# Ten expert weight units in a ring, and the output projection as three passes over split parts

**Profiler page.** How to read it: one execution, slowest core, us unless ns; L and a number is a source line. 1 busy time by engine, 2 the same in 40 slices (tenths; PEclk the granted TensorE clock), 3 DMA queues, 4 the chain that set the end, 5 groups by cost and what they waited for, 6 DMA issues and landing times.

```text
span 833.8 us, 11348 instructions
## 1 busy us (share of the span) xinstructions
PE 739.0 (89%) x4690; PEld 525.3 (63%) x4690; DVE 316.5 (38%) x640; ACT 284.0 (34%) x505; POOL 71.8 (9%) x102
## 2 busy tenths in 40 slices
PE   2999999998898998999889998999987796967993
PEld 2877777965687887879744466555554353533783
DVE  3333342556455565673411172211211111124556
ACT  5422334147483755654402020110100000124364
POOL 0000010044010100000000001111111100000000
PEclk9999999999999999999989998999998988997997
DMA  8233241110000000002191792999999999986002
GB/s 284 99 101 101 75 129 53 50 53 25 1 1 2 1 2 1 1 5 98 64 392 56 315 377 87 411 420 418 421 420 421 419 420 422 415 362 253 1 26 75
DMA packets 41445, 151.61 MB, mean 182 GB/s; under 512 B 5936, under 2 KB 19888, under 8 KB 28336
## 3 DMA queue, kind: packets, MB, share of 16 engines
q1 hardware_dynamic: 36784, 142.39, 43.3%
q0 software_dynamic: 4608, 8.46, 2.7%
HBM read 146.67 MB, written 12.62 MB: 191 GB/s over the span
## 4 chain that ended last, share of the span: by engine, by line
PE 61%; DMA 16%; DVE 8%; ACT 7%; issue 4%; SPq 3%; DVEq 0%; POOL 0%; ACTq 0%; POOLq 0%
PE psum L1479 11%; DMA arena<-w_in 11%; PE psum L1736 8%; PE psum L1648 7%; PE psum L1592 4%; PE psum L1752 3%; DMA arena<-p_in 3%; PE psum L1475 3%; PE psum L1549 2%; PE psum L1816 2%; PE psum L1601 2%; PE psum L1801 2%; SPq L601 2%; PE psum L1678 2%; ACT L780 1%
## 5 line engine op out<-in xcount | busy, mean ns | idle before, releaser
L1736 PE MATMUL psum<-arena 128*64 128x256 f32 x1024 | 123.4, 403 | 23.1 <-DMA arena<-w_in 22.0
L1479 PE MATMUL psum<-parts 128*128 128x512 f32 x528 | 126.3, 399 | 3.5 <-DVE parts L1125 2.2
L1736 PEld LDWEIGHTS psum<-arena 128*64 128x64 f32 x1024 | 77.8, 146 | 73.6 <-DMA arena<-w_in 29.0
L1479 PEld LDWEIGHTS psum<-parts 128*128 128x128 f32 x528 | 99.8, 190 | 29.0 <-issue 8.4
L971 ACT ACTIVATE arena<-psum,arena 128x256 f32<-128x256 f32 x16 | 7.6, 473 | 170.4 <-PE psum L1736 170.4
L1752 PE MATMUL psum<-arena 128*64 128x512 f32 x256 | 58.5, 599 | 7.6 <-ACT arena L973 7.6
L1648 PE MATMUL psum<-arena 128*128 128x512 f32 x128 | 58.6, 611 | 4.8 <-DMA arena<-w_out_in 4.8
L1322 DVE SCALAR_TENSOR_TENSOR arena<-psum,arena 128x256 f32<-128x256 f32 x16 | 7.7, 484 | 142.1 <-ACT arena L971 142.1
L1198 DVE COPY_PREDICATED arena<-arena,psum 128x512 f32<-128x512 uint32 x40 | 29.3, 733 | 63.4 <-PE psum L1601 54.5
L1120 DVE TENSOR_TENSOR parts<-arena,parts 128x2048 fp32r<-128x2048 f32 x13 | 29.8, 2293 | 61.7 <-ACT parts L843 61.7
L1592 PE MATMUL psum<-arena 128*128 128x128 f32 x320 | 43.0, 278 | 6.0 <-ACT arena L906 3.1
(11 more groups left out here) (246 smaller groups left out, 1038.8 us busy)
## 6 DMA issues: line engine op xcount, KB each, us to landing
arena<-w_in SPq DMA_DIRECT2D x64, 1024.0 KB, 24.1
arena<-w2e_in SPq DMA_DIRECT2D x32, 1024.0 KB, 25.7
arena<-w_in_in SPq DMA_DIRECT2D x13, 1024.0 KB, 5.7
arena<-w_out_in SPq DMA_DIRECT2D x2, 2048.0 KB, 8.3
arena<-gate_w_in SPq DMA_DIRECT2D x4, 1024.0 KB, 21.8
arena<-y_rows SPq DMA_DIRECT2D x8, 512.0 KB, 6.7
arena<-x_in SPq DMA_DIRECT2D x4, 512.0 KB, 4.9
arena<-bias_in SPq DMA_DIRECT2D x8, 256.0 KB, 2.9
```

The costliest lines, as they stand in the source:

```text
L1479: ins = pe.matmul(zb, w[:, n % 2, k, c:c + P], h[:, k, :], start=first, stop=last)
L1736: ins = pe.matmul(bank(2 + s)[64 * e:64 * e + 64, m * DE:(m + 1) * DE], x_slot_t[s][:, k, 64 * e:64 * e + 64], sb[w][:, e, k, :], start=(k ...
```

**Timings so far.**

- median of 3 runs: 837.08 us (836.54 to 837.36)
- the profiled execution, its own time: 835.57 us
- its span: 833.8 us
- PE, DVE, ACT, POOL busy: 739.0, 316.5, 284.0, 71.8 us
- DMA from 583.7 to 754.9 us: share 0.98, 404 GB/s

**Computes.**

```python
h += concat(rwkv_out, attn_out) @ w_out        # 512 tokens, 1024 x 1024, float32
h += HierMoE(RMSNorm(h))                       # 32 experts, top-2 in the best group, 1024 -> 256 -> 1024
h += sigmoid(RMSNorm(h) @ Wg + bg) * (p @ Wp)
# rwkv_out: 8 heads x 64, delta-rule scan, GroupNorm per head, bonus, gate
# expert e:  (silu(t @ w1[e]) * (t @ w3[e]) * combine[e]) @ w2[e]
```

**Change tried.** The memory for expert weights becomes a ring of ten 2 MB units in place of three sets of three; unit `3 * i + m` is matrix `m` of pair `i`, and each up product waits for its own matrix. The tenth unit takes the memory of the residual rows `h_res` once they lie in DRAM, and the rows are read back late in the expert stage. Rows of the RWKV preparation get memory of their own for each pair, so that `w_out` is loaded after the first pair. GpSimd splits `w_out` and seven of the eight rows of `y` into a high float32r part and a low part; VectorE splits the last row. Each projection product becomes three float32r matmuls: high by high, high by low, low by high. Waits and buffer names elsewhere follow from this and are cut.

```diff
+        def part_at(kib, n):
+
+            base = [start for start, _ in arena if start <= kib][-1]
+            first = int((kib - base) * 256)
+            return parts[base][:, first:first + n]
...
+        ar_dec = [grid(b, NT, 2, P) for b in (160, 44, 8, 44)]
+
+        def prep_rows(kib):
+
+            return [grid(kib, T)] + [grid(kib - 152, T)] * (NP - 1)
+
+        b_inc, k_inc, b_end, k_end, sgw, iclr, cum, cum_x, dec, cum_e, kkn, knorm = (
+            prep_rows(kib) for kib in (170, 172, 174, 164, 180, 182, 184, 186, 188, 190, 192, 194))
...
+        w_out_lo = part_at(160, KD * D).rearrange("p (k n) -> p k n", k=KD)
+        w_out_hi = part_at(0, KD * D).rearrange("p (k n) -> p k n", k=KD)
+        y_hi_rows = [part_at(60 + 2 * q, T) for q in range(NP)] + [part_at(b, T) for b in (192, 194, 158, 68)]
+        y_lo_rows = [part_at(60 + 2 * (8 + q), T) for q in range(NP)] + [part_at(196 + 2 * q, T) for q in range(NP)]
...
-        NSET = 3
-        w1_sb = [grid(b, 2, KD, DE) for b in (0, 104, 152)]
-        w3_sb = [grid(b, 2, KD, DE) for b in (16, 120, 168)]
-        w2_sb = [grid(b, 2, KE, D) for b in (32, 136, 60)]
+        UNIT_HOME = (120, 136, 152, 168, 60, 0, 16, 32, 88, 104)
+        NUNIT = len(UNIT_HOME)
+
+        def unit(i, m):
+
+            return grid(UNIT_HOME[(3 * i + m) % NUNIT], 2, *((KD, DE), (KD, DE), (KE, D))[m])
...
+        def unit_loaded(eng, i, m):
+
+            turn, home = divmod(3 * i + m, NUNIT)
+            eng.wait_ge(unit_in[home], UNIT_BASE[home] + 32 * (turn + 1))
...
+        SPLIT_ORDER = ("y4", "y5", "y6", "y7", "y0", "y1", "w4", "w5", "w6", "w7", "w0", "w1", "w2", "y2", "w3")
...
             w_out_v = a["w_out"].rearrange("(k p) n -> p k n", p=P)
-            sp.wait_ge(unit_in_used, NP)
+            sp.wait_ge(unit_in_used, 1)
+            sp.wait_ge(prep_out, 1)
+            sp.wait_ge(rp_ready, 1)
+            sp.dma_start(w_out[:, 4:8, :], w_out_v[:, 4:8, :]).then_inc(w_out_in[1], 16)
+            sp.dma_start(w_out[:, 0:4, :], w_out_v[:, 0:4, :]).then_inc(w_out_in[0], 16)
             sp.wait_ge(prep_out, NP)
-            sp.dma_start(w_out[:, 0:4, :], w_out_v[:, 0:4, :]).then_inc(w_out_in[0], 16)
-            sp.wait_ge(rp_ready, NP)
-            sp.dma_start(w_out[:, 4:8, :], w_out_v[:, 4:8, :]).then_inc(w_out_in[1], 16)
             sp.dma_start(router_w, a["router_w"].rearrange("(p k) n -> p k n", k=KD)).then_inc(router_in, 16)
             sp.dma_start(router_b, a["router_b"].to_broadcast([P, NG + NE])).then_inc(router_in, 16)
             sp.wait_ge(y0_mm, NP)
             sp.dma_start(h_res, a["x"].rearrange("(n p) d -> p n d", p=P)).then_inc(res_in, 16)
 
-            def load_up(i, matrices=((w1_sb, "w1"), (w3_sb, "w3"))):
-
-                for sb, w in matrices:
-                    for e in range(2):
-                        src = a[w].rearrange("e (p k) f -> e p (k f)", k=KD)
-                        sp.dma_start(sb[i % NSET][:, e].rearrange("p k f -> p (k f)"), src[i + e * NPAIR]).then_inc(w13_in[i % NSET], 16)
-
-            def load_down(i):
-
+            def load(u):
+
+                i, m = divmod(u, 3)
                 for e in range(2):
-                    src = a["w2e"].rearrange("e (p k) f -> e p (k f)", k=KE)
-                    sp.dma_start(w2_sb[i % NSET][:, e].rearrange("p k f -> p (k f)"), src[i + e * NPAIR]).then_inc(w2e_in[i % NSET], 16)
-
-            sp.wait_ge(prep_mm, 5 * NP)
-            load_up(0)
-            load_down(0)
+                    src = a[("w1", "w3", "w2e")[m]].rearrange("e (p k) f -> e p (k f)", k=(KD, KD, KE)[m])
+                    sp.dma_start(unit(i, m)[:, e].rearrange("p k f -> p (k f)"), src[i + e * NPAIR]).then_inc(unit_in[u % NUNIT], 16)
+
+            sp.wait_ge(q_mm, 2 * NP)
+            sp.wait_ge(rp_ready, NP)
+            for u in (0, 9, 7):
+                load(u)
             sp.wait_ge(yr_ready, NP)
-            load_up(1)
-            load_down(1)
+            load(1)
             for t in range(NT):
                 sp.wait_ge(h_ready, 2 * t + 2)
                 sp.dma_start(token_rows[t * P:(t + 1) * P, 0:D], h_res[:, t, :]).then_inc(rows_out, 16)
             sp.wait_ge(op_mm, 2 * NT)
-            load_up(2)
+            for u in (2, 3):
+                load(u)
             sp.wait_ge(rs2_ready, 2)
             sp.dma_start(token_rows.rearrange("(n p) d -> p n d", p=P)[:, :, D:XW], rs2_wide).then_inc(rows_out, 16)
-            load_down(2)
-
-            for i in range(NPAIR - NSET):
-                for m, sb, w in ((0, w1_sb, "w1"), (1, w3_sb, "w3")):
+            for u in (4, 5, 6):
+                load(u)
+            sp.wait_ge(rows_out, 16 * (NT + 1))
+            sp.wait_ge(route_mm, 1)
+            sp.wait_ge(ss2_done, NT)
+            load(8)
+
+            for u in range(NUNIT, 3 * NPAIR):
+                i, m = divmod(u - NUNIT, 3)
+                if m < 2:
                     sp.wait_ge(up_mm, 2 * i + m + 1)
-                    load_up(i + NSET, ((sb, w),))
-                sp.wait_ge(down_mm, 2 * i + 2)
-                load_down(i + NSET)
+                else:
+                    sp.wait_ge(down_mm, 2 * i + 2)
+                load(u)
+            sp.wait_ge(down_mm, 2 * (NPAIR - 3))
+            sp.dma_start(h_res, token_rows.rearrange("(n p) d -> p n d", p=P)[:, :, 0:D]).then_inc(res_in, 16)
             sp.wait_ge(up_mm, 2 * NPAIR - 2)
...
+            def split_y(row):
+
+                src = z[:, 8 + row, :] if row < NP else y_att[:, row - NP, :]
+                chain(copy(y_hi_rows[row], src))
+                pool.tensor_tensor(y_lo_rows[row], src, y_hi_rows[row].bitcast(F32), ALU.subtract).then_inc(split_ready, 1)
+
+            def split_w(row):
+
+                chain(copy(w_out_hi[:, row, :], w_out[:, row, :]))
+                pool.tensor_tensor(w_out_lo[:, row, :], w_out[:, row, :], w_out_hi[:, row, :].bitcast(F32), ALU.subtract).then_inc(split_ready, 1)
+
             for p in range(NP):
                 for s in range(2):
                     if p:
@@ -729,6 +759,27 @@
                     copy(mats(t_inv_t)(s), ident.unsqueeze(1).to_broadcast([P, 4, P])).then_inc(eye_ready, 1)
                     pool.wait_ge(eye_ready, 2 * p + s + 1)
                 slot(1, p + 1 if p + 1 < NP else None)
+                if p == 0:
+                    pool.wait_ge(unit_in_used, 1)
+                    pool.wait_ge(att_y, NP)
+                    for row in (4, 5, 6):
+                        split_y(row)
+                if p == 1:
+                    pool.wait_ge(yr_ready, 1)
+                    split_y(7)
+                    split_y(0)
+                if p == 2:
+                    pool.wait_ge(yr_ready, 2)
+                    split_y(1)
+                if p == 3:
+                    pool.wait_ge(unit_in_used, NP)
+                    for half in (1, 0):
+                        pool.wait_ge(w_out_in[half], 16)
+                    for row in (4, 5, 6, 7, 0, 1, 2):
+                        split_w(row)
+                    pool.wait_ge(yr_ready, 3)
+                    split_y(2)
+                    split_w(3)
...
-                        dve.tensor_tensor(z[:, 8 + q, :], y_buf, z[:, q, :], ALU.mult).then_inc(yr_ready, 1)
+                        ins = dve.tensor_tensor(z[:, 8 + q, :], y_buf, z[:, q, :], ALU.mult)
+                        if q == NP - 1:
+                            chain(ins)
+                            chain(dve.tensor_copy(y_hi_rows[q], z[:, 8 + q, :]))
+                            ins = dve.tensor_tensor(y_lo_rows[q], z[:, 8 + q, :], y_hi_rows[q].bitcast(F32), ALU.subtract)
+                        ins.then_inc(yr_ready, 1)
...
                 t, n = o // 2, o % 2
-                src = z[:, 8 + k, :] if k < NP else y_att[:, k - NP, :]
-                return pe.matmul(bank(o), src[:, t * P:(t + 1) * P], w_out[:, k, n * 512:(n + 1) * 512], start=start, stop=stop)
-
-            pe.wait_ge(w_out_in[1], 16)
+                hi, lo = (rows[k][:, t * P:(t + 1) * P] for rows in (y_hi_rows, y_lo_rows))
+                w_hi, w_lo = (w[:, k, n * 512:(n + 1) * 512] for w in (w_out_hi, w_out_lo))
+                for x, (y, w) in enumerate(((hi, w_hi), (hi, w_lo), (lo, w_hi))):
+                    ins = pe.matmul(bank(o), y, w, start=(start and x == 0), stop=(stop and x == 2))
+                return ins
+
+            def split_done(what):
+
+                pe.wait_ge(split_ready, SPLIT_ORDER.index(what) + 1)
+
             pe.wait_ge(q_ready, 2 * NP)
             pe.wait_ge(rp_ready, NP)
             pe.wait_ge(y0_ready, NP)
@@ -1660,14 +1724,16 @@
                 slot(k, NP - 1, None)
                 until = min(len(products), done + (3 if k < 7 else 10))
                 for o, row in products[done:until]:
-                    if row == 0 and o == 0:
-                        pe.wait_ge(w_out_in[0], 16)
+                    if o == 0:
+                        split_done(f"y{row}")
+                        split_done(f"w{row}")
```

(62 more changed lines are left out.)

38 lines of the change are left out of this document (14 added, 24 removed).

**Predicted.** TensorE was taken to bound the output projection and full DMA queues the expert stage, which ends when p lands. Savings of 3.6 and 10 us, losses of 1 and 1: 837 - 13.6 + 2 = 825.5 us; predicted 825, range 816 to 833.

**Outcome.** Faster: a run takes 0.68% less time than it did.

| | before | after |
|---|---|---|
| median | 836.74 us (834.0 to 838.8, 7 runs) | 830.62 us (828.1 to 834.7, 7 runs) |
| the profiled execution, its span | 833.8 us | 828.5 us |
| ratio to before | 1 | 0.9932, 95% interval 0.9913 to 0.9952 |

The kernel became 0.68% faster, 5.7 us by the ratio (the medians differ by 6.1 us), where 12 us were forecast. The time lies in the stated range, but the gain is less than half of what the text expected.

A forecast was written before the change was run, and what follows sets the result against it.

The forecast's parts named there:

- two side effects: GpSimd's splitting around the last RWKV pair and more loads ahead of the first gather, each forecast to lose 1 us.
- Two float32 matmuls 0.86 us a product, three float32r passes 0.70 us: 10 us saved.: In the output projection, 64 products each save 0.16 us when three float32r matmuls replace two float32 ones: 10 us.
- The early load of w_out saves 3.6 us, not the 7.75 us of the wait.: Before the projection, the 7.75 us wait ends, but 2.99 us of matmuls and their evacuation remain: 3.6 us saved.
- GpSimd's splitting fits beside the last pair and costs 1 us.: Eight w_out rows take 32 us beside about 38 us before the projection; 1 us added for late rows and pair delays.
- the way to a slower kernel: GpSimd splits at half the assumed speed, slowing VectorE in every pair; projection 15 us late, 839 us; slower given 0.06.
- The first gather loses 1 us to the loads ahead of it.: At the expert stage, more loads queue ahead of the first gather: 1 us lost.
- The tenth unit takes 5 us out of the bound stretch and the read back of the residual rows puts 5 us in.: In the DMA-bound expert stage, the unit removes 2 MB, 5 us; the read back adds 2 MB ahead of p: no gain.
- Finer waits of the up products help nothing where the queues bind.: In the expert stage, the finer waits help only an engine that is not the bound: nothing gained.

The follow-up runs named there:

- The three edits: Against the changed kernel: w_out split behind the last pair's first state copy, units 6 and 8 loaded behind two gathers, residual rows read behind p; 820.34 us, ratio 0.9813.

**Why the prediction got the direction and missed the size.**

The kernel took 0.9932 of the time before, 5.7 us less (medians 836.7 and 830.6 us), where 12 were forecast. **The main cause of the gain is the output projection in three float32r passes**: with the float32 products put back alone, and the splitting with them gone, the kernel took 839.05 us, ratio 1.0042, 9.2 us more than the changed kernel. **The main cause of the shortfall is that two side effects were priced at 1 us each and cost 4.6 and 3.2 us: GpSimd's splitting, which held up VectorE in the RWKV pairs, and the weight loads that crowd the first gather of token rows.** The measured price of the two together: with the residual rows read back behind p the kernel took 825.48 us (ratio 0.9875), and with the splitting moved off a VectorE copy and two weight loads moved behind the first gathers as well it took 820.34 us (ratio 0.9813), 5.2 us less. The read back itself, 4.8 us, is no part of the shortfall, as the forecast had counted it against the tenth unit. All three undone gave 10.0 us.

Step by step, with the sizes from the stages of the two profiles (one execution each, from the end of RWKV pair 0 on):

- **Two float32 matmuls 0.86 us a product, three float32r passes 0.70 us: 10 us saved.** Right. In kernels that both load w_out early, the projection took 60.2 us with float32 products and 49.3 us with three passes, 10.9 us. The whole stretch shrank by 12.9 us. The other 2 us were not in the forecast and hid part of its misses. They lie at the start of the projection: in the kernel before, TensorE had stood idle 4.8 us for w_out, its first six matmuls took 4.91 us against 2.81 us with the early load, and single ones up to 1220 ns where the median is 593, half the speed; the granted clock in the window of that wait was 0.83. With the early load, float32 matmuls took at most 667 ns.
- **The early load of w_out saves 3.6 us, not the 7.75 us of the wait.** Right: 3.5 us. TensorE still had matmuls to do and an evacuation to wait for, and this is 4.9 to 5.0 us in all kernels with the early load. The text subtracted 2.99 us of matmuls and, for the evacuation, some 1.2 us for which it gave no row.
- **GpSimd's splitting fits beside the last pair and costs 1 us.** Wrong, and this is the first step that failed: it cost 4.6 us. The rate was near (27.5 us for eight rows, 32 forecast), and no product waited for a part. The cost lay in VectorE, which the text named only as the way to a slower kernel. In the last pair of heads two 64x64 copies of the state took 2.52 us, up to the end of a GpSimd subtraction, instead of 0.38. TensorE waited 2.2 us for them, and the stretch up to that pair's end grew by 3.6 us; the trace suggests that the rest was lost because the two halves of the work on TensorE, which had alternated, then waited for each other once (from one masked copy, VectorE's predicated copy out of PSUM, to the third it took 8.9 us instead of 5.1). With GpSimd made to start behind that copy, the stretch of pairs 1 to 3 took 154.4 us as before the change (158.1 with it), and the time fell by 2.2 us by the ratios, with intervals that overlap a little. The splitting of the other pairs therefore cost that stretch nothing, and the feared way to a slower kernel, half the rate and every pair slowed, did not come. In pair 0 two VectorE operations with both inputs in SBUF took 1.65 and 1.72 us beside the splitting, against 0.69 and 0.74, and the pair, from its first masked copy on, lost another 1.0 us (31.0 against 30.0 us, 30.0 again without splitting). That is blocking of single instructions and not a general slowing: other VectorE instructions of the same stretch, such as the masked copies that read PSUM, kept their 0.73 us. It goes the other way too: of eight equal GpSimd subtractions one took 2.67 us and not about 2.35, where a VectorE masked copy with its source in SBUF had begun before it. The Trainium skill, page "SBUF — State Buffer", section "Who interferes with whom", states that VectorE and GpSimd share one pair of SBUF ports as an exclusive lock: a VectorE instruction in a two-port mode, which a copy can enter, and a GpSimd instruction exclude each other, and whichever was issued first holds the pair for its whole length; a VectorE instruction with two SBUF inputs contends with a GpSimd instruction that reads SBUF. The trace agrees: the copy (2.33 us, its partner had passed in 0.19) and the operation of 1.65 us began 0.06 and 0.23 us after a GpSimd subtraction and ended only behind it. In which mode the copy ran, no run shows.
- **The first gather loses 1 us to the loads ahead of it.** Mis-sized, the second step that failed: 3.2 us, and more behind it. The parts of w_out and y occupy the places of five weight units and the residual rows that of a sixth, so six of the ten units were loaded between the end of the projection and the first expert product, three before the change; the queues were full there (share 1.01, against 0.66). The first gather landed in 8.23 us instead of 3.5, and TensorE stood idle 2.8 us for it. The first up products after that idle time took 8.78 us instead of 7.13, with a mean granted clock of 0.69 in their first 5.4 us, so partly at the lower level of 1.2 GHz, against 1.00 (2.4 GHz) before. With two units moved behind the gathers the first landed in 3.6 us, the first expert product came 4.7 us sooner and took 7.13 us. The Trainium skill, page "DMA: Bandwidth & Descriptors", section "Queues, rings and completion order", says that each DMA engine takes turns between the queues that have work, packet by packet; the gather, on a queue of its own, landed at 502.4 us while the weight loads issued ahead of it moved 0.92 MB more up to 506.4 us, and in the bound stretch of the changed kernel a gather landed in 8.4 us (median) where a load of w2e took 29.4 us from issue to landing. So the trace agrees that a gather need not wait for all the weights ahead of it, though beside them the first took 2.4 times as long.
- **The tenth unit takes 5 us out of the bound stretch and the read back of the residual rows puts 5 us in.** Right, and it is the most useful line. With nine units and no read back the kernel took 829.5 us, as with ten. With ten units and the read back moved behind p it took 825.48 us, 4.8 us less than the changed kernel. The expert stage ends by the bytes ahead of p, so it matters which bytes stand ahead of it. The stage was not quite neutral: p came 2.7 us later after the first expert product, of which 1.7 us are the slow first products (5.4 us to the first freed unit, 3.7 before); with nine units, where these products took 7.13 us, p came 1.6 us sooner than with ten. The remaining 1.0 us, and 0.8 us behind p, are not explained.
- **Finer waits of the up products help nothing where the queues bind.** It fits the trace: TensorE waited 17.6 us for weights instead of 22.0, and 14.7 us for p instead of 5.7. It was not tested alone.

Moving the gathers ahead of two units gained 4.7 us up to the first expert product, but p then landed 2.9 us later behind it, as the two units came to stand ahead of p, and the time showed no gain (829.88 us, ratio 0.9931). The three edits alone gave 2.2, 0 and 4.8 us by the ratios, and 10.0 us together. That they are worth more together than alone is not shown: each of these numbers is uncertain by about 2 us, and the stages of the single profiles give 2.4, 2.1 and 4.8 us alone against 10.0 together.

In sum the text forecast -3.6, -10, +1, +1 and 0, together -11.6 us; the profiles show -3.5, -12.9, +4.6, +3.2, +2.7 and +0.8, together -5.1 us, for 5.7 us by the timed ratio. The range held the time, since it allowed for losses, and since the projection gained 2.9 us more than the forecast; the sum named one loss (splitting) too small by 3.6 us and one (gather, with the slow products behind it) by about 4.

**What to carry to other kernels.**

Before work goes to an idle GpSimd, list the VectorE instructions that will run beside it: copies from SBUF to SBUF and operations with two SBUF inputs on the critical chain can each be held up until a GpSimd instruction ends (here up to 2.1 us), so put the work behind them or cut it small. In a stretch that the DMA queues bind, count the bytes ahead of the transfer that ends it, and put everything not needed by then behind it. Memory given to new intermediate parts is memory that prefetches lose: ask where those loads go now, and which small urgent transfer they meet there.

**What the runs showed that was not expected.**

- A VectorE copy of 64x64 float32 took up to 2.33 us beside a GpSimd subtraction of 2.34 us, against 0.19 us alone, and the 2.1 us grew to 3.6 us in the pair, as the trace suggests because two alternating halves on TensorE lost their overlap.
- An idle time of 2.8 us on TensorE went with 64 matmuls in 8.78 us instead of 7.13; with 3.8 us (the splitting moved) they took 9.07 us, with 1.8 us (nine units) 7.13 us, and with none (two weight loads behind the gathers) 7.13 us.
- The gather took 3.5 us with the queues at a share of 0.27 and 8.2 us at 1.01, though it has a queue of its own. In the bound stretch of both kernels its median is over 8 us.
